# Output projection of the state space branch in plain fp32, and the expert weights loaded one stage later

## What was changed

The state space output projection takes its weights from the ring as they come, and its activations unsplit from `hT32`, which lies in the z buffer. ScalarE writes the columns of the first 128 tokens and VectorE those of the second. As the z buffer is now read until the projection ends, the load of the first query weights is issued after the first unit of W_O instead of the first unit of this projection.

```diff
-WHOLE = [*range(U_UQKVX, U_GAB), *range(U_WO, UNITS)]
+WHOLE = [*range(U_UQKVX, U_GAB), *range(U_SSD, UNITS)]
...
+        hs_tile0, hs_tile1 = sig("hs_tile0", 2), sig("hs_tile1", 2)
...
                         sp.dma_start(gnat, gffn_d[L].partition_broadcast(P)).then_inc(gnat_in.sem, 16)
+                    if n == U_WO:
                         sp.dma_start(wq, wq_d[L * PH].rearrange("p (k c) -> p k c", k=TT)).then_inc(wq_in.sem, 16)
...
-                weights_lo(U_GAB, U_WO)
+                weights_lo(U_GAB, U_SSD)
...
-            xT = (hx32,)
+            xT, sT = (hx32,), (hT32,)
...
+                        elif src is sT:
+                            pe.wait_ge(hs_tile0.sem, at(hs_tile0, kt // 4 + 1))
+                            pe.wait_ge(hs_tile1.sem, at(hs_tile1, kt // 4 + 1))
...
-                    columns_T(J_SSD + i, U_SSD + 2 * i, hT, ready=0 if i == 0 else None)
+                    columns_T(J_SSD + i, U_SSD + 2 * i, sT, ready=0 if i == 0 else None)
...
-                    for n in range(max(made[0], U_GAB), min(upto, U_WO)):
+                    for n in range(max(made[0], U_GAB), min(upto, U_SSD)):
...
-                        norm_hi(lambda k: xT_full.at(L, 4 + k), pr("g_ssd"))
+                        for half in range(2):
+                            act.wait_ge(xT_full.sem, xT_full.at(L, 4 + 2 * half + 1))
+                            for k in range(4):
+                                kt = 4 * half + k
+                                m = A(hT32[:, kt, 0:P], M[half][:, k * P:(k + 1) * P], ACT.Copy,
+                                      scale=pr("g_ssd")[:, kt:kt + 1])
+                            m.then_inc(hs_tile0.sem, 1)
...
                 for half in range(2):
-                    norm_T(lambda k: hi_made.at(L, 2 + k), pr("g_ssd"), (half,))
+                    dve.wait_ge(xT_full.sem, xT_full.at(L, 4 + 2 * half + 2))
+                    for k in range(4):
+                        kt = 4 * half + k
+                        m = TS(hT32[:, kt, P:2 * P], M[2 + half][:, k * P:(k + 1) * P], pr("g_ssd")[:, kt:kt + 1], None,
+                               ALU.mult)
+                    m.then_inc(hs_tile1.sem, 1)
                     s5_branch(2 + half)
```

More of the change, by code:

```diff
@@ L236, in build @@
         xn_ready = sig("xn_ready", 8, 2)
-        xT_full, hi_made, hT_ready = sig("xT_full", 16, 4), sig("hi_made", 10, 2), sig("hT_ready", 8, 2)
+        xT_full, hi_made, hT_ready = sig("xT_full", 16, 4), sig("hi_made", 6, 2), sig("hT_ready", 4, 2)
         hT32_late = sig("hT32_late", 2)
+        hs_tile0, hs_tile1 = sig("hs_tile0", 2), sig("hs_tile1", 2)
         hx_tile0, hx_tile1 = sig("hx_tile0", 2), sig("hx_tile1", 2)
@@ L544, in peer_query @@
                     if first and half == 0 and kt % 4 == 0:
-                        pe.wait_ge(hT_ready.sem, hT_ready.at(L, 6 + kt // 2))
+                        pe.wait_ge(hT_ready.sem, hT_ready.at(L, 2 + kt // 2))
                     q = slice(kt * SEQ + half * P, kt * SEQ + (half + 1) * P)
@@ L1073, in _ @@
                           M[(4, 0)[tt] + kb][:, :], ACT.Copy).then_inc(pTx_ready.sem, 1)
-                assert made[0] == U_WO
+                assert made[0] == U_SSD
                 def query_out(h):
@@ L1726, in _ @@
                 norm_rows(x, root_ready.at(L, 4), gain=gnat)
-                norm_T(lambda k: hi_made.at(L, 6 + k), None)
+                norm_T(lambda k: hi_made.at(L, 2 + k), None)
                 dve.wait_ge(sk_ready.sem, sk_ready.at(L, 1))
```

## What the kernel has to compute

```python
branch_c = ssd_mixer(ssd_z, ssd_xbc, ssd_dt, ...) @ w_ssd_out[i]   # ssd_mixer ends in rmsnorm(y * silu(z), ssd_norm)
g = jax.nn.sigmoid(gates.reshape(b, l, N_BRANCH, D_MODEL))
merged = g[:, :, 0] * branch_a + g[:, :, 1] * branch_b + g[:, :, 2] * branch_c
x = x + merged @ w_o[i]
x = x + memory_cross_attention(rmsnorm(x, norm_xattn[i]), ...)
x = x + peer_ffn(rmsnorm(x, norm_ffn[i]), peer_wq[i], ...)          # 8 heads, 16 experts per token and head
```

## Baseline

| what | value |
|---|---|
| time, median of 3 (lowest to highest) | 2157.22 us (2155.61 to 2159.67) |
| the profiled execution's own time | 2155.25 us |
| its span | 2153.3 us |
| PE (TensorE matmul) busy | 1813.9 us, 84% |
| DVE (VectorE) busy | 1485.4 us, 69% |
| ACT (ScalarE) busy | 946.6 us, 44% |
| POOL (GpSimd) busy | 844.6 us, 39% |
| chain of waits: PE, DMA, DVE | 40%, 22%, 21% |
| L407, L408, L409 (the three split products), 768 each | 230.3, 217.3, 217.3 us busy |
| L406, plain fp32 with 256 columns, x608 | 135.7 us busy, 383 ns a record |
| load of `wq`, 16 times 1024 KB, issue to landing | 8.9 us |

### Profiler output for the unedited kernel

One profiled execution on the slowest core, in us unless ns is written; L12 is line 12 of the kernel. 1 busy time (PEld: TensorE's weight loads), 2 busy tenths in 40 slices (PEclk: granted clock), 3 DMA queues, 4 the chain that ended last, 5 costly groups with the idle time before them and its releaser, 6 DMA issues.

```text
span 2153.3 us, 25857 instructions
## 1 busy us (share of the span) xinstructions
PE 1813.9 (84%) x7346; PEld 1073.1 (50%) x7346; DVE 1485.4 (69%) x3102; ACT 946.6 (44%) x2317; POOL 844.6 (39%) x622
## 2 busy tenths in 40 slices
PE   7999998488788788787989999974888888888876
PEld 6859995244344344242568699843344343343322
DVE  6894363677877877867768835546777777778765
ACT  4447442244444444444445464322454454444443
POOL 1016750144444444444400176502444344344452
PEclk9999999699999999999999999997999999999999
DMA  5344543399999999999933344525999999999997
GB/s 200 117 148 129 155 148 98 159 420 421 421 422 422 422 422 422 422 422 421 391 100 109 128 157 128 168 70 213 420 421 422 422 422 422 422 422 422 422 422 292
DMA packets 103426, 655.92 MB, mean 305 GB/s; under 512 B 11440, under 2 KB 11440, under 8 KB 35504
## 3 DMA queue, kind: packets, MB, share of 16 engines
q0 software_dynamic: 73728, 536.90, 60.0%
q1 hardware_dynamic: 29616, 117.98, 16.3%
HBM read 652.74 MB, written 2.10 MB: 304 GB/s over the span
## 4 chain that ended last, share of the span: by engine, by line
PE 40%; DMA 22%; DVE 21%; ACT 5%; issue 5%; DVEq 4%; POOL 2%; ACTq 1%; POOLq 0%; SPq 0%
DMA arena<-in_table,idx 22%; PE psum L569 15%; PE psum L406 6%; DVE psum L1358 5%; PE psum L407 5%; PE psum L408 5%; PE psum L409 5%; DVE arena L1549 1%; POOL arena L355 1%; PE psum L419 1%; ACT gates L1102 1%; DVE xn L1153 1%; DVE arena L1516 1%; ACTq L1089 1%; ACT small L1099 1%
## 5 line engine op out<-in xcount | busy, mean ns | idle before, releaser
L569 PE MATMUL psum<-arena,gates 128*128 128x512 f32 x2048 | 1003.8, 636 | 263.1 <-ACT gates L1102 262.9
L355 POOL DMA_INDIRECT arena<-in_table,idx x512 | 602.7, 1177 | 900.7 <-PE psum L569 608.7
L1358 DVE CUSTOM_DVE_ANT_0 psum<-arena,xn 128x1024 f32<-128x1024 f32 x512 | 631.4, 1233 | 288.6 <-DMA arena<-in_table,idx 257.2
L569 PEld LDWEIGHTS psum<-arena,gates 128*128 128x128 f32 x2048 | 386.3, 200 | 847.9 <-ACT gates L1102 484.4
L374 POOL TENSOR_TENSOR w_lo<-ring,w_hi 128x1024 fp32r<-128x1024 f32 x88 | 231.0, 2644 | 313.3 <-ACT w_hi L911 312.8
L1097 ACT ACTIVATE small<-small 128x1 f32<-128x1 f32 x512 | 102.7, 201 | 553.7 <-DVE small L1358 553.3
L407 PE MATMUL psum<-h_hi,w_hi 128*128 128x256 f32 x768 | 230.3, 300 | 2.2 <-POOL w_lo L374 1.7
L1102 ACT ACTIVATE gates<-const,small 128x128 f32<-128x128 f32 x512 | 205.6, 402 | 37.1 <-PE psum L569 2.0
L409 PE MATMUL psum<-h_hi,w_lo 128*128 128x256 f32 x768 | 217.3, 283 | 0.0
L408 PE MATMUL psum<-h_lo,w_hi 128*128 128x256 f32 x768 | 217.3, 283 | 0.0
L1099 ACT ACTIVATE small<-small 128x1 f32<-128x1 f32 x512 | 150.7, 294 | 35.4 <-issue 0.4
(11 more groups left out here) (309 smaller groups left out, 2034.1 us busy)
## 6 DMA issues: line engine op xcount, KB each, us to landing
ring<-in_units SPq DMA_DIRECT2D x176, 512.0 KB, 3.5
zs<-in_wq SPq DMA_DIRECT2D x16, 1024.0 KB, 8.9
arena<-in_table,idx POOLq DMA_INDIRECT x512, 12.9
par<-in_par SPq DMA_DIRECT2D x2, 799.0 KB, 6.4
arena<-in_mem SPq DMA_DIRECT2D x1, 1024.0 KB, 6.6
x<-in_x SPq DMA_DIRECT2D x1, 1024.0 KB, 8.6
memT_scratch<-arena SPq DMA_DIRECT2D x1, 1024.0 KB, 4.1
uT<-in_g_ffn SPq DMA_DIRECT2D x2, 512.0 KB, 5.2
```

Source lines behind the costliest of these rows:

```text
L355: pool.indirect_dma_start(out=rows[:, k % SLOTS, :], out_offset=None, in_=table_d, in_offset=bass.IndirectOffsetOnAxis(ap=idx[:, tt, k:k + ...
L569: m = nc.tensor.matmul(M[2 * tt + half][:, :], diag[:, k % 4, :], rows[:, k % SLOTS, D + half * HALF:D + (half + 1) * HALF], start=(first ...
L1358: V.tensor_tensor_reduce(out=junk, in0=rows[:, s, 0:D], in1=xn[:, tt, :], scale=1.0, scalar=0.0, op0=ALU.mult, op1=ALU.add, accum_out=act_ ...
```

## Measured

About level: a run takes 0.26% more time than it did.

| | time, median (lowest to highest) |
|---|---|
| before | 2159.24 us (2155.61 to 2160.47), 11 executions |
| after | 2164.17 us (2160.14 to 2169.03), 11 executions |
| ratio after to before | 1.0026, 95% interval 1.0018 to 1.0033 |

The changed kernel is slower by 0.26%, that is 5.6 us (0.0026 x 2159.24), with an interval of 3.9 to 7.1 us. Its profiled execution took 2166.11 us, span 2164.3 us, against 2155.25 and 2153.3 us for the kernel before. These two executions lie 11 us apart, twice the difference of the two kernels, so the traces have to be read stage by stage.

What follows compares the result with a forecast made beforehand. The prediction took TensorE to set the pace where the change acts: 2157.2 us, plus 9.3 us for plain matmuls in both layers, less 0.7 us for the wait on h_lo, gives 2165.8 us, range 2161 to 2170.

Steps and rivals of the forecast that it cites:

- Split 23.04 us, plain 27.7 us, +4.7 us a layer: State space output projection: 64 plain matmuls at 0.433 us replace 192 split ones at 0.12 us, 9.3 us more in both layers.
- A wait of TensorE in layer two for the low part of the split activations (h_lo) falls away, 0.7 us: Layer two's projection: TensorE's next matmul started at 1365.68 instead of 1365.07, with a slow first one; about 0.7 us gained.
- The relief of ScalarE, GpSimd and VectorE is worth nothing here: Projection: sixteen weight roundings and subtractions a layer leave ScalarE and GpSimd, already ahead of TensorE; faster VectorE is not waited for.
- The later load of the query weights is hidden: During W_O: issued some 3.3 us in, landing about 9 us later, rounded near 14 us; ScalarE's root wanted at 26 us.
- The gathers of the expert rows, and with them the end, move by the whole delay, +8.6 us in all: After the projection and W_O: gathers start later by the whole delay, +9.3 less 0.7 us, ending at 2165.8 us.
- strongest way to no slower: Projection stage: VectorE's additions set the pace; freeing them returns some 4 us a layer, ending at 2158 us; within 0.2%: 0.08.

## Review

### Why the prediction was right, and what it mis-sized

The prediction was 2165.8 us, that is 8.6 us more than before; measured were 2164.17 us and 5.6 us more. Part of the nearness of the two times is luck: the prediction started from 2157.2 us, and the kernel before came out at 2159.24 us over more executions, which hid 2.0 us of an increase that was forecast too large.

The main cause of the slowdown is TensorE's rate. Three split fp32r products of a tile by 256 tokens leave every 0.12 us, 0.36 us together; one plain fp32 product takes 0.432 us. A layer has 64 tiles in this projection, and TensorE works through them without a gap (in layer one before, in both layers after), so the projection went from 23.04 to 27.63 us, at a granted clock of 1.00 in both. The whole stage, from the transposes before it to those after W_O, went from 69.67 to 70.09 us in the four stages of two kernels with the split projection, to 73.90 to 74.31 us in the four of two executions with the plain one. Changing the number of plain matmuls shows that this is what the time hangs on: with 56, 64 and 72 a layer (an eighth of the work left out, all of it, an eighth of it done twice) the kernel took 2157.34, 2163.74 and 2169.51 us.

Point by point:

- *Split 23.04 us, plain 27.7 us, +4.7 us a layer*: right. Measured 27.63 us in both layers, +4.6 us. That a plain fp32 product is four passes (in "FP8 and Floating Point Precision", section "TensorE Precision Notes", the Trainium skill lists high and low halves in all four combinations) agrees roughly with the trace: 0.432 us is 3.6 times the 0.12 us of one fp32r product, not 4 times. The split leaves out low times low and takes 0.36 us, a sixth less than 0.432.
- *A wait of TensorE in layer two for the low part of the split activations (h_lo) falls away, 0.7 us*: true of that one trace, where the projection took 23.74 us. With only the load of the query weights moved, the split kernel had no such wait (23.05 us in layer two), so 0.7 us is not shown as an average.
- *The relief of ScalarE, GpSimd and VectorE is worth nothing here*: right for this stage. With the rounding and subtracting of the weights put back and their results unused, the stage took 74.27 and 74.20 us, although a VectorE addition then lasted 2.72 us instead of 0.69 us. The Trainium skill says in "GPSIMD Engine Reference", section "Key points", that GpSimd shares its SBUF interfaces with VectorE and contends with its instructions that have two SBUF inputs; the trace agrees, at 2.72 against 0.69 us. VectorE then waits for TensorE anyway, 1.88 us and then 5.43 us at a time.
- *The later load of the query weights is hidden*: right. Moved alone, it changed nothing: ratio 1.0001 (0.9993 to 1.0010). ScalarE's rounding of them ended 11.6 us after the start of the output projection W_O, where about 14 us were forecast. The prediction had ScalarE's next operation, the root of the next normalisation, 26 us after that start. It is 30.25 us by the trace of before, whose 26.84 us are the idle time in front of the root, so there was more room than it said.
- *The gathers of the expert rows, and with them the end, move by the whole delay, +8.6 us in all*: this is the step that was mis-sized. The stage lost what was forecast (4.4 + 4.3 = 8.7 us, mean of the plain executions less mean of the split ones), but the kernel is only 5.6 us slower (3.9 to 7.1), and 5.8 us (3.2 to 8.4) when it was timed again. Part of the difference can be placed. From the first to the last row product (VectorE's product of a gathered expert row) of layer one's expert stage there are 658.97 and 659.52 us in the two kernels with the split projection, and 657.45 to 658.10 us in all five executions with the plain one: 1.4 us given back. It arises at the last rows. Timeline of VectorE near the end of that stage, kernel before:

```profile
1073.93 1.23 DVE L1358 CUSTOM_DVE_ANT_0 psum<-arena,xn 128x1024 f32<-128x1024 f32 x1 [1.18 <-DMA arena<-in_table,idx]
...
1077.92 1.23 DVE L1358 CUSTOM_DVE_ANT_0 psum<-arena,xn 128x1024 f32<-128x1024 f32 x1 [2.70 <-DMA arena<-in_table,idx]
```

and the same two row products in the kernel after:

```profile
1082.82 1.23 DVE L1369 CUSTOM_DVE_ANT_0 psum<-arena,xn 128x1024 f32<-128x1024 f32 x1 [1.18 <-DMA arena<-in_table,idx]
...
1085.40 1.23 DVE L1369 CUSTOM_DVE_ANT_0 psum<-arena,xn 128x1024 f32<-128x1024 f32 x1 [1.29 <-DMA arena<-in_table,idx]
```

  The wait for a gathered row is 1.29 us instead of 2.70 us. In layer two the same distance is 648.5 to 649.0 us with either projection. Why the rows come sooner in layer one was not tried and stays open. It is not the relief of GpSimd, since the kernel with that work put back shows it too (657.79 us), and not the later load of the query weights, since the split kernel with that load moved does not (659.52 us).

  Some 2 us more are given back somewhere, and no run shows where. They are no matter of how long the projection takes: against the split stages (139.6 us for both layers together) the stages of the kernels with 56, 64 and 72 plain matmuls differ by +1.9, +8.7 and +15.2 us, the whole times by their ratios (0.9990, 1.0026, 1.0054) by -2.2, +5.6 and +11.7 us, so each keeps 3.1 to 4.1 us less than its stages lost (each ratio is uncertain by 1.6 to 2.7 us). The traces cannot place the rest, because outside the two stages the seven profiled executions took from 2010 to 2019 us, whatever the kernel.

  One source of that scatter can be seen. It is the stretch of layer one from the transposes after W_O to the first row product. Busy time by stretch, TensorE (length, busy time, count, granted clock, DMA share, GB/s), first the changed kernel in its second profiled execution, then the kernel with 56 plain matmuls:

```profile
355.75:426.46 70.71, 36.22 (x200) 0.77 0.26 95
```

and

```profile
352.95:427.29 74.34, 39.28 (x200) 0.73 0.24 90
```

  Over the seven executions this stretch took 70.71, 70.71 and 71.49 us where the granted clock was 0.76 or 0.77 in the mean, 72.27 us where it was 0.74, and 74.03 to 74.34 us where it was 0.73. Both layers together, the stretch averages 144.3 us in the two kernels with the split projection and 142.8 us in the five executions with the plain one. That could be most of what is left, but the difference of 1.5 us is smaller than the 3.9 us between the five plain ones, so it is not shown to come from the change.

The prediction's strongest way to no slower, that VectorE's additions pace the stage and get faster beside an idle GpSimd, did not come about: with 56 plain matmuls instead of 64 the projection was shorter by 3.45 us a layer and the stage with it (70.80 and 70.68 us), so TensorE set the pace.

The traces alone would have misled: the profiled executions lie 11.0 us apart, but 4.9 us of that were there ahead of the projection, and about 4.5 of these arose between 73 and 103 us, around a fall of the granted clock to 0.50 at 80 to 85 us. In a second execution of the same program the clock stayed at 1.00 there and the delay was gone.

### What to carry to other kernels

Where TensorE set the pace and the splitting kept up on the other engines, three fp32r products were faster than one plain fp32 product (0.36 against 0.432 us on 256 columns), and taking work off engines that were waiting anyway bought nothing. Size such a swap by the distance between matmul starts, not by the length of the records: three of 283 ns against two of 382 ns would have the plain product as the faster one. And before two traces are subtracted, check the granted clock and the start of the first stretch that the change touches.

### What the runs showed of the hardware beyond that

- The granted clock can fall in one execution and not in the next, of the same program at the same place: 0.61, 0.50 and 0.86 in three stretches of 5 us from 75 to 90 us in one, 1.00 in all three in another, with TensorE 14.87 us of 15 busy in both. It cost that execution about 4.5 us: it was 0.5 us behind the kernel before at 73 us (73.96 against 73.45) and 5.0 us behind at a block of 64 matmul records that both kernels have (102.85 against 97.81 us).
- Beside a weight subtraction on GpSimd a VectorE addition with both inputs in SBUF (the on-chip buffer) lasted up to 2.72 us instead of 0.69 us (128x512), while a VectorE operation that reads one of its inputs from PSUM (where matmul results land) kept its 0.69 us beside it.
- From the transposes after W_O to the first row product of layer one, the mean granted clock differed between executions (0.73 to 0.77), and the stretch took from 74.34 to 70.71 us with it.
